# Decode key and value pages gathered through the recurrence, in an eight-core hybrid decoder step

## What was changed

Four page buffers serve keys and values alike. GpSimd gathers the first four key pages at step 6 of the recurrence (before: four steps ahead of its end), and then two pages every 5 steps from step 16 on, eight times, so that 20 pages are asked for inside the recurrence. The rest stage begins with 32 gate units (before 27). The key pages are scored two at a time from the 31st unit on, every third unit; the softmax and the turning of the probabilities follow inside the rest stage, in one PSUM bank and, for the turned ones, in the place of the scores; the value pages are summed two at a time behind every second unit from the 68th on. Only the new token's value product stays behind a `w_br_ssm` unit. The first product after the rest stage now waits for the attention outputs of the prompt (`s_yal`).

```diff
-A_GATES = 27
+A_GATES = 32
-CQ_STEP = 6
+PREP_STEP, CQ_STEP = 2, 6
-DEC_STEP = N_REST - N_PAGES - 1
+DEC_STEP, DEC_EACH = 31, 3
-PROB_STEP = 2
+NEW_AT, EXP_AT, PROB_AT, PROB_EACH = 24, 25, 27, 2
+VAL_AT = 37
+GATHER_FIRST, GATHER_AT, GATHER_EACH, GATHERS = 6, 16, 5, 8
+GLU_BANK, VAL_BANK = 6, 5
-K_RING, V_RING = 4, 6
-VAL_STEP = 12
+PAGE_RING = 4
+VAL_STEP = 6
...
-    prob_d = at("prob_d", [P, N_PAGES, ROWS], F32, o_v + 8192)
+    prob_d = at("prob_d", [P, N_PAGES, ROWS], F32, o_past_ring)
...
             for x, t in [(h_run[:, :, :], 0)] + [(hs[:, :, :, t - 1], t) for t in range(1, OWN_P)]:
-                if t == OWN_P - 4:
+                if t == GATHER_FIRST:
                     pool.wait_ge(s_used, U_REST)
                     pool.wait_ge(s_xo, 2)
-                    for i in range(K_RING):
+                    for i in range(PAGE_RING):
                         gather(i)
+                two, at_t = divmod(t - GATHER_AT, GATHER_EACH)
+                if at_t == 0 and 0 <= two < GATHERS:
+                    gather(PAGE_RING + 2 * two)
+                    gather(PAGE_RING + 2 * two + 1)
                 next_state(x, t)
             pool.sem_inc(s_scan, 1)
-            for i in range(K_RING, K_RING + 2):
-                gather(i)
...
-            for i in range(K_RING + 2, N_PAGES + K_RING):
-                gather(i)
-            pool.wait_ge(s_used, u_rest("x", UD - 1) + 1)
-            for i in range(N_PAGES + K_RING, N_PAGES + V_RING):
-                gather(i)
-            for i in range(N_PAGES + V_RING, 2 * N_PAGES):
+            for i in range(PAGE_RING + 2 * GATHERS, 2 * N_PAGES):
                 gather(i)
...
-                if 0 <= i - DEC_STEP < N_PAGES:
-                    decode_scores(i - DEC_STEP)
-            new_scores()
+                at_i = i - DEC_STEP
+                two, at_two = divmod(at_i, DEC_EACH)
+                if at_two == 0 and 0 <= two < N_PAGES // 2:
+                    decode_scores(2 * two)
+                    decode_scores(2 * two + 1)
+                if at_i == NEW_AT:
+                    new_scores()
+                b, at_b = divmod(at_i - PROB_AT, PROB_EACH)
+                if at_b == 0 and 0 <= b <= DEC_GROUPS:
+                    turn_probs(b)
+                two, at_two = divmod(at_i - VAL_AT, 2)
+                if at_two == 0 and 0 <= two < N_PAGES // 2:
+                    decode_values(2 * two)
+                    decode_values(2 * two + 1)
...
                 if j == 0:
-                    pe.wait_ge(s_vl, KD)
+                    pe.wait_ge(s_yal, len(V_BANKS))
                 product(pe, U_GLU + n, t, tiles(y1_hi), tiles(y1_lo), j, UH)
```

More of the change, by code:

```diff
@@ L201, in page_ring @@
 def page_ring():
-    slot = [i % K_RING for i in range(N_PAGES)] + [i % V_RING for i in range(N_PAGES)]
-    before = [max((j for j in range(i) if slot[j] == slot[i]), default=None) for i in range(2 * N_PAGES)]
-    return slot, before, [slot[:i + 1].count(slot[i]) for i in range(2 * N_PAGES)]
+    slot = [i % PAGE_RING for i in range(2 * N_PAGES)]
+    before = [i - PAGE_RING if i >= PAGE_RING else None for i in range(2 * N_PAGES)]
+    return slot, before, [i // PAGE_RING + 1 for i in range(2 * N_PAGES)]
 def two_pi_parts():
@@ L374, in build @@
     scores = in_x("scores", [ROWS, N_PAGES * PAGE])
-    page += [in_x(f"page{i}", [P, HEADS * P]) for i in range(2, K_RING)]
-    page += [at(f"page{i}", [P, HEADS * P], F32, o_v + (i - K_RING) * HEADS * P * 4) for i in range(K_RING, V_RING)]
+    page += [in_x(f"page{i}", [P, HEADS * P]) for i in range(2, PAGE_RING)]
     mask_p = at("mask_p", [P, SEQ], F32, o_bs)
@@ L619, in gate_bank @@
     def gate_bank(g):
-        return (0, 1, 0, 3, 5, 3, 3, 3)[g]
+        return (0, 1, 0, 3, 3, 3, 3, 3)[g]
     def turned():
@@ L678, in build @@
     s_lfp = sem("past_logf_landed")
-    s_page = [sem(f"page_landed{i}") for i in range(V_RING)]
+    s_page = [sem(f"page_landed{i}") for i in range(PAGE_RING)]
     s_pgu = sem("page_used")
@@ L1123, in _ @@
                     act.activation(y1_hi[:, :, :], y1[:, :, :], ACT.Copy).then_inc(s_y1h, 1)
+                if i == DEC_STEP + EXP_AT:
+                    act.wait_ge(s_dmax, 1)
+                    act.activation(scores[:, :], scores[:, :], ACT.Exp, bias=dec_stat[:, 1:2], accum_out=dec_sum[:, 0:1])
+                    act.activation(new_sc[:, 1, :], new_sc[:, 0, :], ACT.Exp, bias=dec_stat[:, 1:2],
+                                   accum_out=dec_sum[:, 1:2]).then_inc(s_dex, 1)
+                b, at_b = divmod(i - DEC_STEP - PROB_AT, PROB_EACH)
+                if at_b == 0 and 0 <= b < DEC_GROUPS:
+                    act.wait_ge(s_dtr, b + 1)
+                    act.activation(prob_d[:, 4 * b:4 * b + 4, :].rearrange("p a n -> p (a n)"), ps[:, DEC_BANK, :],
+                                   ACT.Copy).then_inc(s_dpc, 1)
+                if at_b == 0 and b == DEC_GROUPS:
+                    act.wait_ge(s_dtr, b + 1)
+                    act.activation(new_pt[:, :], ps[0:DEC_SEQ, DEC_BANK, 0:ROWS], ACT.Copy).then_inc(s_npt, 1)
                 if kind != "gate":
@@ L1151, in _ @@
                 act.activation(ya_hi[:, heads, 0:OWN_P], sums[:, :, 0:OWN_P], ACT.Copy).then_inc(s_yah, 1)
[L1152 to L1155, removed]
             def glu_gate(t):
@@ L1160, in glu_gate @@
                 for k in range(4 * t, 4 * t + 4):
-                    act.activation(sig[:, k, :], ps[:, 4 + t, (k % 4) * OWN:(k % 4 + 1) * OWN], ACT.Sigmoid,
+                    act.activation(sig[:, k, :], ps[:, GLU_BANK + t, (k % 4) * OWN:(k % 4 + 1) * OWN], ACT.Sigmoid,
                                    bias=vecs[:, V_BGLU + k:V_BGLU + k + 1]).then_inc(s_sig, 1)
@@ L1173, in _ @@
                     glu_gate(0)
[L1174 to L1180, removed]
                 if n == V_NEW_STEP:
@@ L1188, in _ @@
                     act.wait_ge(s_vtr, 1)
-                    act.activation(v_new[:, :].rearrange("p (a n) -> p a n", a=2), ps[0:DEC_SEQ, 4:6, :], ACT.Copy)\
+                    act.activation(v_new[:, :].rearrange("p (a n) -> p a n", a=2), ps[0:DEC_SEQ, GLU_BANK:GLU_BANK + 2, :], ACT.Copy)\
                        .then_inc(s_vnew, 1)
@@ L1194, in _ @@
                     act.wait_ge(s_drec, 1)
-                    act.activation(o_rows[:, :, :].rearrange("p g d -> p (g d)"), ps[:, 2, 0:2 * P], ACT.Copy,
+                    act.activation(o_rows[:, :, :].rearrange("p g d -> p (g d)"), ps[:, VAL_BANK, 0:2 * P], ACT.Copy,
                                    scale=dec_stat[:, 3:4]).then_inc(s_vnew, 1)
@@ L1542, in decode_scores @@
                     else:
-                        pe.wait_ge(s_gate, 5)
+                        pe.wait_ge(s_cqc, 1)
                     pe.wait_ge(s_d4, gr + 1)
@@ L1554, in new_scores @@
             def new_scores():
-                out = ps[:, 4, 0:DEC_SEQ]
+                out = ps[:, DEC_BANK, 0:DEC_SEQ]
+                pe.wait_ge(s_dev, DEC_GROUPS)
                 pe.matmul(out, sel_s[:, :], neg_cum[:, SEQ:T], start=True, stop=False, skip_group_check=True)
@@ L1559, in new_scores, with glu_turn, decode_values, turn_probs @@
                     r = slice(32 * (h % 4), 32 * (h % 4) + 32)
-                    mm = pe.matmul(ps[r, 4, 0:DEC_SEQ], qz[:, h, :], k_new[:, h, :], start=False, stop=h >= HEADS - 4,
+                    mm = pe.matmul(ps[r, DEC_BANK, 0:DEC_SEQ], qz[:, h, :], k_new[:, h, :], start=False, stop=h >= HEADS - 4,
                                    skip_group_check=True)
                 mm.then_inc(s_dsc, 1)
+            def glu_turn(t):
+                pe.wait_ge(s_zev, t + 1)
+                for k in range(4 * t, 4 * t + 4):
+                    mm = pe.transpose(ps[:, GLU_BANK + t, (k % 4) * OWN:(k % 4 + 1) * OWN], z_nat[:, k * P:(k + 1) * P],
+                                      ident[0:OWN, 0:OWN])
+                mm.then_inc(s_ztr, 1)
+            def decode_values(p):
+                i = N_PAGES + p
+                if p < N_PAGES:
+                    if p == 0:
+                        pe.wait_ge(s_npt, 1)
+                    pe.wait_ge(s_dpc, p // 4 + 1)
+                    pe.wait_ge(s_page[page_slot[i]], 16 * page_times[i])
+                for h in range(HEADS):
+                    r, cols = slice(32 * (h % 4), 32 * (h % 4) + 32), slice(h * P, (h + 1) * P)
+                    stationary, values = (prob_d[:, p, r], page[page_slot[i]][:, cols]) if p < N_PAGES else \
+                        (new_pt[:, r], v_new[:, cols])
+                    mm = pe.matmul(ps[r, VAL_BANK, (h // 4) * P:(h // 4 + 1) * P], stationary, values, start=p == 0 and h < 4,
+                                   stop=p == N_PAGES, skip_group_check=True)
+                mm.then_inc(s_pgu if p < N_PAGES else s_pv, 1)
+            def turn_probs(b):
+                if b:
+                    pe.wait_ge(s_dpc, b)
+                else:
+                    pe.wait_ge(s_dex, 1)
+                if b == DEC_GROUPS:
```

(39 more changed lines are left out.)

## What the kernel has to compute

```python
k_past = cache_k[l][page_table].reshape(n_seq, n_pages * PAGE_SIZE, N_HEADS, HEAD_DIM)
v_past = cache_v[l][page_table].reshape(n_seq, n_pages * PAGE_SIZE, N_HEADS, HEAD_DIM)
...
s_past = (jnp.einsum('bqhd,bkhd->bhqk', q, k_past).astype(jnp.float32) * scale
          + r_past[:, :, None, :] + c_new[:, :, :, None])
...
p = jax.nn.softmax(jnp.concatenate([s_past, s_new], axis=-1), axis=-1)
out = (jnp.einsum('bhqk,bkhd->bqhd', p[..., :n_past].astype(v.dtype), v_past)
       + jnp.einsum('bhqk,bkhd->bqhd', p[..., n_past:].astype(v.dtype), v))
```

## Where the time went without the edit

| what | value |
|---|---|
| median of 3 runs | 1082.48 us |
| profiled execution, its own time | 1082.78 us |
| span of its slowest core (core 3) | 1080.6 us |
| PE, DVE, ACT, POOL busy | 94%, 74%, 58%, 29% |
| chain that ended last | PE 49%, DMA 26%, DVE 17%, ACT 5% |
| bytes moved by DMA, mean rate | 274.79 MB, 254 GB/s |
| weight units of w_up, w_down | 176 and 88, 512.0 KB each |

### One profiled run, no edit

One profiled execution on the slowest core, in us unless ns is written; L12 is line 12 of the kernel. 1 busy time (PEld: TensorE's weight loads), 2 busy tenths in 40 slices (PEclk: granted clock), 3 DMA queues, 4 the chain that ended last, 5 costly groups with the idle time before them and its releaser, 6 DMA issues.

```text
span 1080.6 us, 15624 instructions; the slowest of 8 cores (1068.8 to 1080.6 us)
## 1 busy us (share of the span) xinstructions
PE 1015.0 (94%) x5978; PEld 680.0 (63%) x5978; DVE 796.2 (74%) x1005; ACT 622.7 (58%) x776; POOL 313.7 (29%) x507
## 2 busy tenths in 40 slices
PE   5989999999889999989987999999999999999998
PEld 4769999999634778766644565554444544444453
DVE  5986666785679756646654998888887878877786
ACT  5633333442547544534753767876666767666665
POOL 2592344217599888833240000000000000000000
PEclk9999999999979999999998999999999999999999
DMA  8555223012486976798999999999999999999997
GB/s 270 186 180 190 79 62 116 21 40 89 144 261 190 304 242 214 229 299 272 325 329 265 312 328 338 326 340 326 333 337 328 341 329 330 332 331 335 324 339 237
DMA packets 79769, 274.79 MB, mean 254 GB/s; under 512 B 10172, under 2 KB 10340, under 8 KB 78988
## 3 DMA queue, kind: packets, MB, share of 16 engines
q1 hardware_dynamic: 74384, 255.59, 72.5%
q0 software_dynamic: 5168, 17.94, 5.2%
q10 hardware_dynamic: 144, 0.28, 0.1%
HBM read 272.59 MB, written 1.18 MB: 253 GB/s over the span
## 4 chain that ended last, share of the span: by engine, by line
PE 49%; DMA 26%; DVE 17%; ACT 5%; issue 3%; SPq 0%; ACTq 0%; DVEq 0%
PE ps L532 15%; DMA w_raw<-w_up 13%; DVE w_lo L508 10%; DMA w_raw<-w_down 9%; PE ps L522 7%; PE ps L518 6%; PE ps L519 6%; ACT w_hi L493 3%; DMA page<-cache_v,idx 2%; PE ps L1500 1%; PE ps L1501 1%; PE ps L1505 1%; PE ps L1318 1%; PE ps L1530 1%; PE ps L1523 1%
## 5 line engine op out<-in xcount | busy, mean ns | idle before, releaser
L508 DVE TENSOR_TENSOR w_lo<-w_raw,w_hi 128x1024 fp32r<-128x1024 f32 x464 | 573.7, 1252 | 183.0 <-ACT w_hi L493 177.4
L493 ACT ACTIVATE w_hi<-w_raw 128x1024 fp32r<-128x1024 f32 x464 | 486.4, 1058 | 290.8 <-PE ps L532 77.9
L518 PE MATMUL ps<-w_hi,x_hi 128*68 128x512 f32 x352 | 140.3, 398 | 1.6 <-ACT w_hi L493 1.4
L519 PE MATMUL ps<-w_hi,x_lo 128*68 128x512 f32 x352 | 138.5, 394 | 0.0
L522 PE MATMUL ps<-w_lo,x_hi 128*68 128x512 f32 x352 | 114.8, 407 | 5.9 <-DVE w_lo L508 1.5
L532 PE MATMUL ps<-xn_hi,w_hi 128*128 128x258 f32 x512 | 108.9, 295 | 11.1 <-ACT xn_hi L957 11.1
L532 PE MATMUL ps<-xn_lo,w_hi 128*128 128x258 f32 x512 | 105.6, 288 | 0.5 <-DVE xn_lo L1839 0.5
L532 PEld LDWEIGHTS ps<-xn_hi,w_hi 128*128 128x128 f32 x512 | 82.0, 194 | 14.2 <-issue 12.1
L532 PEld LDWEIGHTS ps<-xn_lo,w_hi 128*128 128x128 f32 x512 | 81.2, 194 | 1.3 <-DVE xn_lo L1839 1.3
L522 PEld LDWEIGHTS ps<-w_lo,x_hi 128*68 128x68 f32 x352 | 40.6, 138 | 62.7 <-DVE w_lo L508 49.9
L518 PEld LDWEIGHTS ps<-w_hi,x_hi 128*68 128x68 f32 x352 | 48.5, 138 | 45.4 <-ACT w_hi L493 15.1
(11 more groups left out here) (400 smaller groups left out, 1494.2 us busy)
## 6 DMA issues: line engine op xcount, KB each, us to landing
w_raw<-w_up SPq DMA_DIRECT2D x176, 512.0 KB, 13.9
w_raw<-w_down SPq DMA_DIRECT2D x88, 512.0 KB, 14.2
w_raw<-w_gate SPq DMA_DIRECT2D x64, 512.0 KB, 5.6
w_raw<-w_kvu SPq DMA_DIRECT2D x48, 512.0 KB, 5.7
w_raw<-w_out SPq DMA_DIRECT2D x32, 512.0 KB, 8.2
w_raw<-w_q SPq DMA_DIRECT2D x16, 512.0 KB, 5.9
w_raw<-w_br_ssm SPq DMA_DIRECT2D x16, 512.0 KB, 12.7
w_raw<-w_br_att SPq DMA_DIRECT2D x16, 512.0 KB, 11.3
```

The costliest lines, as they stand in the source:

```text
L493: act.activation(w_hi[hi_slot[n]][:, :], w_raw[s][:, :], ACT.Copy).then_inc(s_hi, 1)
L508: eng.tensor_tensor(w_lo[s][:, :], w_raw[s][:, :], w_hi[hi_slot[n]][:, :].bitcast(F32), ALU.subtract)\
L518: pe.matmul(out, hi(KU * j + kt), whi[:, cols], start=j == 0 and kt == 0, stop=False)
L519: pe.matmul(out, lo(KU * j + kt), whi[:, cols], start=False, stop=False)
```

## Forecast, written ahead of the run

TensorE was taken to bound 350 to 450 us, the weight stream the time after the rest stage, near 528 us. Terms of -21 - 4 + 16 + 3 + 1 = -5 and some 4 us more gain gave 1073 us, range 1060 to 1086.

## On the chip

Slower: a run takes 0.81% more time than it did.

The changed kernel takes 1091.11 us in the median of four runs (1090.07 to 1093.28); the kernel before took 1082.05 us beside it. In some executions (one of the kernel before took 1131.24 us) the cores of one die show a lower granted clock and the time is some per cent longer; medians are over all runs, ratios leave these out. The ratio is 1.0081, with a 95% interval of 1.0062 to 1.0099: the change costs about 0.8%, 9 us. The profiled execution spans 1089.4 us on its slowest core, core 4.

A forecast was written before the change was run, and what follows sets the result against it.

The forecast's parts named there:

- 21 us for the value pages: Behind the rest stage: value pages no longer hold up the weight stream; 21 us counted of 25.7 us.
- 4 us for the slower stream from 550 to 600 us: Trough of 286 instead of 326 GB/s at 550 to 600 us: worth 6 us, 4 counted as gain.
- the sum: Whole kernel: -21 - 4 + 16 + 3 + 1 = -5, and some 4 us more gained by the stream.
- A value page was priced at 1.01 us: Rest stage, TensorE: 16 matmuls take 1.01 us per value page, adding 16 us for all.
- The turns of the probabilities: Rest stage, TensorE: turning the probabilities adds 3 us, estimated by the value page's row.
- the one on waits: Value pages in the rest stage: four-deep ring makes TensorE wait some 3 us more; 1 us left after offset.
- 3 us of idle time: TensorE at 450 to 500 us: 3 us idle, laid to crowded key pages, goes in part.
- the way to the other side: Rest stage: GpSimd's late pages add some 42 us, about 1110 us; chance of slower by over 2%: 0.07.
- The gain of 4 us by filling the DMA's free share: At 350 to 450 us: pages fill the DMA's free share, so the stream gains some 4 us more.

The follow-up runs named there:

- four edits: Changed kernel with gathers every 3 steps, turning and value sums two units later, 27 gate units first, `s_yal` wait behind first GLU products: 1078.56 us, ratio 0.9957.

## Afterwards

### Why the prediction was wrong

The kernel got slower by 9 us (1082.05 to 1091.11 us, ratio 1.0081) where 1073 us, 9 us faster, were forecast, and the time lies outside the forecast range of 1060 to 1086 us. The main cause: in the rest stage (the 88 weight units from about 300 to 550 us, which TensorE bounds) and right behind it the change put TensorE behind four waits that were not there before (on core 4: key pages 7.7 us, exponential 4.4 us, first x unit 3.9 us, attention outputs 4.5 us), each with a stretch of half clock behind it. In the median core the rest stage got 9.7 us of idle time, 10.3 us of low clock (what TensorE's busy time lost to a granted clock below 1.00) and 11.7 us of work longer and ended 29.1 us later, while what follows it got only 19.1 us shorter. With four edits that aim at these waits and nothing taken out of the moved work, the kernel took 1078.56 us, ratio 0.9957 (0.9937 to 0.9978) to the kernel before.

- **The relief of the weight stream was sized rightly as a whole.** The forecast took 21 us for the value pages and 4 us for the slower stream from 550 to 600 us, 25 us. From the end of the rest stage to the end of the kernel the median core became 19.1 us shorter (554.5 to 535.4 us), and 25.0 us shorter (529.5 us) once the wait for the attention outputs was moved behind the first GLU products. No run tells the two terms apart. The wait itself, which the diff shows plainly in a changed line, was in no term of the sum.
- **The moved work was sized too large.** A value page was priced at 1.01 us by a row at 546 us, where the kernel before ran at half clock:

```profile
546.00:548.00 2.00, 2.00 (x20) 1.03 (x19) 0.81 (x2) 1.19 (x2) 0.39 (x2) 0.50 1.00 309
```

(length, busy time of PE, PEld, DVE, ACT and POOL, granted clock, DMA share, GB/s). At full clock two pages take 1.08 us, so 16 pages take 8.6 us in place of 16. The turns of the probabilities were put at 3 us; their four groups of transposes take 0.60 to 1.12 us each, some 3 us, as forecast. Together that is 11.6 us, and the traces show 11.7 us more work in the stage. The error was in the change's favour, so it hid a part of the miss.
- **The step that failed is the one on waits.** The forecast said that the ring of four page buffers should make TensorE wait some 3 us more, set it against 3 us of idle time of the kernel before, and left 1 us. The traces show 9.7 us more idle time in the rest stage and, behind the waits, 10.3 us more low clock, for which the sum had no term. A wait of 4.98 us for a key page was followed by a stretch at 0.50 in which TensorE, busy 10.00 of 10 us, ran 56 matmuls. A sum by the length of the waits is too small in a stage that TensorE bounds.
- **The idle time set against it was misread.** The forecast laid 3 us of idle time from 450 to 500 us to crowded key pages. In the kernel before no core waits for a key page; on core 3 TensorE waited there for these two:

```profile
PE ps L518 <- ACT gates_b L1144: 2.2, 1, 2.2
PE ps L1545 <- DVE decay L2033: 1.0, 1, 1.0
```

(a gate evaluation on ScalarE and the decays on VectorE). Spreading the pages could not take this away.
- **Three of the four waits were in the diff and not in the forecast.** The exponential: ScalarE has it behind the splitting of an x unit that TensorE turns just before it waits, so that on core 4 the maximum, ready at 447.7 us, is used only from 458.7 us on; turning the probabilities two units later took the wait away and 5.4 us of the time. The first x unit: with 32 gate units ahead it is asked for behind a 12.8 us stand of the weight queue that the 31st unit causes; with 27, the x waits vanish on all cores and the rest stage ends 12.1 us earlier, in which the wait for the exponential has a part, as it fell from 4.4 to 0.4 us as well (the time itself, two runs of 1083.97 and 1088.25 us, is less sure). The attention outputs: with their wait moved, 4.2 us less.
- **The fourth was named as the way to the other side, with the wrong size.** Key pages late because GpSimd gathers at the pace of the recurrence: forecast as 3 us for each of 14 pairs, 42 us. The traces show 1.8 to 7.7 us in all. Yet gathering two pages every 3 steps in place of every 5 gained only 1.2 us of the time, within the noise. GpSimd then stands inside the recurrence for buffers, the recurrence ends 10 us later (481.1 in place of 471.3 us on core 4), and the pages that can only be gathered behind it are late at the values. The two jobs on GpSimd's one queue hold each other up.
- **The gain of 4 us by filling the DMA's free share** was seen only at 350 to 400 us (298 in place of 264 GB/s). From 400 to 450 us the rate was 209 in place of 215 GB/s, though the share before was only 0.66 there, and from 450 to 500 us 156 in place of 279 GB/s: a TensorE that waits or runs at half clock frees buffers of the weight ring later.
- **A gain that the forecast did not name** worked against the miss: behind the 7th gate unit, at about 300 us, TensorE was 3.1 us ahead in the median core, where it had waited 5.2 us for VectorE (core 3) and no longer does. That fits the earlier preparation of the new keys and queries.

Was it the moved work after all? It is 11.7 us, and the 25.0 us that can be won behind the rest stage would pay for that. With the same work in the same stage and the four waits removed, the kernel is faster than the one before, although waits for value pages of 6.2 to 8.5 us came in their place: the rest stage then has 16.9 us of idle time and 9.3 us of low clock (19.6 and 16.8 us in the changed kernel). So most of what these edits won in the stage, 7.5 us against 2.7, is clock. What filling a wait is worth is less clear. With 18 matmuls, whose results are thrown away, in the wait for the exponential the clock stayed at 1.00 from 460 to 480 us (0.74 with the wait) and the first value page came 5.5 us earlier, but between 530 and 542 us seven of eight cores fell to half clock (two without the filling), and the kernel stayed at 1092.17 us. Why they fell there is open.

### What to carry to other kernels

When work moves from a stage that the stream bounds into one that TensorE bounds, list every wait that the moved work brings, by what each engine's program does between producer and consumer, and price each with the half clock that may follow, not with its length alone. An issuing queue is an order: a load that moves behind a queue's long wait is late by that wait, and gathers that are put inside a recurrence stretch the recurrence too. Take the price of one piece of work from a row at full clock: check the granted clock of the few microseconds it lies in. And before idle time is counted as a reserve, look up what ended it.

### What the runs showed of the hardware

On core 4 of the changed kernel gaps on TensorE of 4 to 5 us were followed by half clock for longer than the gap: 0.67 and 0.50 in the 20 us around and behind the key page's 4.98 us, 0.54 in the 10 us with the exponential's 4.38 us. Half clock lasted while TensorE had work: 10.00 of 10 us busy at 0.50 from 440 to 450 us. Matmuls whose results are thrown away, put into such a gap, kept the clock at 1.00. They were only seen to shift the place of the loss, not to remove it: the kernel took 1092.17 us with them and 1091.11 us without.

Busy time less the time lost to the granted clock was a steady measure of work: 199.7 to 200.9 us on the eight cores before, 211.6 to 212.8 us after, and 216.2 us in the median with the 18 matmuls (4.33 us) added.

The same 512 KB page landed sooner in the changed kernel: from issue to landing the median was 6.5 us for key pages and 8.9 us for value pages (core 4), against 8.7 and 14.0 us in the kernel before (core 3). The DMA engines were busy 0.75 and 0.81 of the time where the changed kernel fetches its key and value pages (360 to 440 and 480 to 530 us), and 0.88 and 1.00 where the kernel before does (465 to 520 and 520 to 570 us).
